# Output projections of token tiles 0 and 1 run inside the last HGRN unit, with norms, transposes and routing in another order

### What does this kernel compute?

```python
def _mixer(h, w_in, b_in, w_out, lb, hg_norm, sinks, rel_bias):
    ...
    o_rec = _hgrn2(hq, hf, hi, hg, lb, hg_norm)
    o_att = _swa_sink_attention(...)
    return jnp.concatenate([o_rec, o_att], axis=-1) @ w_out

# in reference():
h = _layer_norm(x) * (1.0 + sc1) + sh1
mix = _mixer(h, ...)
x = _layer_norm(ALPHA * x + gt1 * mix, ln1_g[l], ln1_b[l])
h = _layer_norm(x) * (1.0 + sc2) + sh2
ffn = _hier_moe(h, w_group[l], b_group[l], w_sub[l], b_sub[l], w1[l], w3[l], w2[l])
# in _hier_moe:
g_logits = (xt @ w_group + b_group)
_, g_sel = lax.top_k(g_logits, 1)
e_logits = (xt @ w_sub + b_sub).reshape(T, N_GROUPS, EXPERTS_PER_GROUP)
...
top_v, top_i = lax.top_k(e_logits, TOP_K)
```

### What does the change do?

The projections of token tiles 0 and 1 (32 products) are issued in the last period, in the quarters where z stood in the others (`EARLY_AT` says how many in each of the 12 steps). They use banks 0 and 1, and ScalarE copies each finished half, unscaled, into the tile's place in `x2`, an array that holds the input of z until then and is not used by the recurrence after it. VectorE takes tiles 0 and 1 from there. TensorE goes on with tiles 2 and 3 without waiting for the last head, and waits for it at tile 4. The transposes and routings stand at other places between the projections, and ScalarE evacuates the transposes of a tile up to two tiles later. The load of expert weights that waited for the last projection still does.

```diff
@@ -39,6 +39,7 @@
 QW = D // Q4
 NE = 32
 SETS = 3
+EARLY = 2
 MAX_BLOCKS = 2 * T // BLK + NE
 MAX_EXPERT = T // BLK
 AHEAD = [18, 20, 1, 14, 24, 4, 11, 27, 5, 21, 3, 19, 13, 7, 26, 2, 15, 10, 28, 8, 17, 0, 16, 12, 23, 9, 6, 22, 25]
@@ -252,6 +253,7 @@
             sem("mix_done"), sem("mix_read"), [sem("xr_in0"), sem("xr_in1")], sem("r_in"), sem("n2_ready"),
             [sem("n2_out0"), sem("n2_out1")], sem("t2_done"), sem("t2_evac"), sem("rt_done"), sem("rt_read"))
         pads_ready, rows_out = sem("pads_ready"), sem("rows_out")
+        early_done, early_out = sem("early_done"), sem("early_out")
         rexp_in, rexp_out, onehots, ranked, slots_ready, table_done, table_ready, plan_ready, order_ready = (sem(n) for n in (
             "rexp_in", "rexp_out", "onehots", "ranked", "slots_ready", "table_done", "table_ready", "plan_ready", "order_ready"))
         w1_in, w3_in, w2_in = ([sem(f"{n}_in{b}") for b in range(3)] for n in ("w1", "w3", "w2"))
@@ -355,7 +357,7 @@
             sp.wait_ge(z_done, Z_ALL)
             load_gate_up(0, slice(0, 1))
-            sp.wait_ge(mix_done, NT)
+            sp.wait_ge(mix_done, NT - EARLY)
             load_down(0, slice(0, 1))
             load_gate_up(1, slice(1, 2))
             load_down(1, slice(1, 2))
@@ -596,6 +598,11 @@
                 act.wait_ge(ms_done, u + 1)
                 link(nc.scalar.activation(rms, bank(7), ACT.Ln, bias=eps))
                 nc.scalar.activation(rms, rms, ACT.Exp, scale=-0.5).then_inc(rms_ready, 1)
+
+            def take_early(t):
+                for half in range(2):
+                    act.wait_ge(early_done, 2 * t + half + 1)
+                    nc.scalar.activation(x2[:, t, half * HALF:(half + 1) * HALF], bank(half), ACT.Copy).then_inc(early_out, 1)
             act.wait_ge(y_cleared, 16 * NT)
             for period in range(UNITS + 1):
@@ -627,11 +634,15 @@
                         act.wait_ge(kdt_done, u + 1)
                         nc.scalar.activation(kdT, bank(2), ACT.Copy).then_inc(kdt_evac, 1)
                     elif part3 == 1:
-                        for lv in (4, 5):
-                            exp_level(u, lv)
+                        exp_level(u, 4)
+                        if period == UNITS:
+                            take_early(0)
+                        exp_level(u, 5)
                     else:
                         act.wait_ge(ho_done, u + 1)
                         nc.scalar.activation(sq, bank(6), ACT.Square).then_inc(sq_ready, 1)
+                        if period == UNITS:
+                            take_early(1)
             rms_root(UNITS - 1)
@@ -646,13 +657,7 @@
             act.dma_start(wr[:, :, NG:36], w_sub[0].rearrange("(p k) n -> p k n", p=P)).then_inc(r_in, 16)
             act.dma_start(br[:, 0:NG], b_group.broadcast_to([P, NG])).then_inc(r_in, 16)
             act.dma_start(br[:, NG:36], b_sub.broadcast_to([P, NE])).then_inc(r_in, 16)
-            for t in range(NT):
-                root(0)
-                root(1)
-                act.wait_ge(n2_ready, t + 1)
-                act.dma_start(n2_d[t * P * Q4:(t + 1) * P * Q4, :].rearrange("(p q) c -> p (q c)", q=Q4), rbuf[t % 2]).then_inc(n2_out[t % 2], 16)
-                if t + 2 < NT:
-                    act.dma_start(xr[t % 2], x[0, (t + 2) * P:(t + 3) * P, :]).then_inc(xr_in[t % 2], 16)
+            def evac_norm(t):
                 act.wait_ge(t2_done, t + 1)
                 if t >= 2:
                     act.wait_ge(rt_done, t - 1)
@@ -660,6 +665,19 @@
                     last = nc.scalar.activation(h2T[t % 2][:, half * HALF:(half + 1) * HALF], bank(4 + half), ACT.Copy)
                 last.then_inc(t2_evac, 1)
                 nc.scalar.activation(x2[:, t, :], x2[:, t, :], ACT.Copy, scale=ALPHA).then_inc(x2_scaled, 1)
+
+            for t in range(NT):
+                if t >= 2:
+                    evac_norm(t - 2)
+                if t == NT - 1:
+                    evac_norm(t - 1)
+                root(0)
+                root(1)
+                act.wait_ge(n2_ready, t + 1)
+                act.dma_start(n2_d[t * P * Q4:(t + 1) * P * Q4, :].rearrange("(p q) c -> p (q c)", q=Q4), rbuf[t % 2]).then_inc(n2_out[t % 2], 16)
+                if t + 2 < NT:
+                    act.dma_start(xr[t % 2], x[0, (t + 2) * P:(t + 3) * P, :]).then_inc(xr_in[t % 2], 16)
+            evac_norm(NT - 1)
             act.wait_ge(rexp_in, 1)
             nc.scalar.activation(gexp, gexp, ACT.Exp).then_inc(rexp_out, 1)
@@ -1051,13 +1069,16 @@
             dve.wait_ge(pads_ready, 1)
             dve.wait_ge(r_in, 16 * 9)
             for t in range(NT):
-                dve.wait_ge(mix_done, t + 1)
+                if t < EARLY:
+                    dve.wait_ge(early_out, 2 * t + 2)
+                else:
+                    dve.wait_ge(mix_done, t - EARLY + 1)
                 dve.wait_ge(xr_in[t % 2], 16 * (t // 2 + 1))
                 if t >= 2:
                     dve.wait_ge(n2_out[t % 2], 16 * (t // 2))
                     dve.wait_ge(t2_done, t - 1)
                 r = rbuf[t % 2]
-                V.tensor_tensor(r, bank(2 * (t % 2), 2), gt1, ALU.mult).then_inc(mix_read, 1)
+                V.tensor_tensor(r, x2[:, t, :] if t < EARLY else bank(2 * (t % 2), 2), gt1, ALU.mult).then_inc(mix_read, 1)
                 dve.wait_ge(mix_read, t + 1)
                 link(V.scalar_tensor_tensor(r, xr[t % 2], ALPHA, r, ALU.mult, ALU.add))
                 normalise(r, x2[:, t, :], 0)
@@ -1434,12 +1455,33 @@
             pe.wait_ge(v_evac, NT)
             pe.wait_ge(o_evac, 16)
+            wo = [slot(s).rearrange("p (m n) -> p m n", m=4) for s in (0, 3)]
+            EARLY_M = (4, 5, 6, 7, 0, 1, 2)
+            EARLY_AT = (3, 3, 3, 3, 2, 2, 0, 3, 3, 3, 3, 4)
+            early_steps = iter([(t, half, m) for t in range(EARLY) for half, m in
+                                [(0, m) for m in EARLY_M] + [(1, m) for m in EARLY_M] + [(0, 3), (1, 3)]])
+
+            def mix_step(t, half, m):
+                if m == EARLY_M[0] and t:
+                    pe.wait_ge(early_out, 2 * (t - 1) + half + 1)
+                if m == 3:
+                    pe.wait_ge(head_out, UNITS - 1)
+                step = M(bank(half), lhsT=mixT[:, m, t * P:(t + 1) * P], rhs=wo[m // 4][:, m % 4, half * HALF:(half + 1) * HALF],
+                         start=(m == EARLY_M[0]), stop=(m == 3))
+                if m == 3:
+                    step.then_inc(early_done, 1)
+
             for name in ("hf", "hq", "hg"):
                 arrived(pe, name)
             for period in range(UNITS + 1):
                 u = period - 1
                 for part3 in range(3):
                     z = Z0 + 3 * period + part3
+                    if period == UNITS and part3 == 0:
+                        arrived(pe, "wo0")
+                        pe.wait_ge(piece_in[3], 16 * 8)
+                        z_free(Z_ALL)
+                        z_free(Z_ALL + 1)
                     if period < UNITS:
                         z_free(z)
                         st = view(("hf", "hq", "hg")[part3])[:, :, (period // 2) * P:(period // 2 + 1) * P]
@@ -1449,6 +1491,10 @@
                         if u < 0:
                             continue
                         step = 4 * part3 + quarter
+                        if period == UNITS:
+                            for _ in range(EARLY_AT[step]):
+                                t, half, m = next(early_steps)
+                                mix_step(t, half, m)
                         if step == 0 and u:
                             mean_square(u - 1)
                         elif step == 1:
@@ -1468,12 +1514,6 @@
             mean_square(UNITS - 1)
-            pe.wait_ge(head_out, UNITS)
-            pe.wait_ge(o_evac, 16)
-            arrived(pe, "wo0")
-            pe.wait_ge(piece_in[3], 16 * 8)
-            wo = [slot(s).rearrange("p (m n) -> p m n", m=4) for s in (0, 3)]
-
             def transpose_norm(t):
                 pe.wait_ge(n2_ready, t + 1)
                 if t:
@@ -1490,18 +1530,38 @@
                              start=(k == 0), stop=(k == KD - 1))
                 last.then_inc(rt_done, 1)
-            for t in range(NT):
-                if t >= 2:
+            pe.wait_ge(early_out, 2 * EARLY)
+            for t in range(EARLY, NT):
+                if t >= EARLY + 2:
                     pe.wait_ge(mix_read, t - 1)
+                if t == NT // 2:
+                    pe.wait_ge(head_out, UNITS)
                 for half in range(2):
                     for m in range(8):
                         last = M(bank(2 * (t % 2) + half), lhsT=mixT[:, m, t * P:(t + 1) * P],
                                  rhs=wo[m // 4][:, m % 4, half * HALF:(half + 1) * HALF], start=(m == 0), stop=(m == 7))
-                    if half == 0 and t >= 2:
-                        route(t - 2)
+                    if half == 0:
+                        if t == 4:
+                            route(0)
```

(20 more changed lines are left out.)

### What does the profiler show before the change?

How to read it: one execution, slowest core, us unless ns; L and a number is a source line. 1 busy time by engine, 2 the same in 40 slices (tenths; PEclk the granted TensorE clock), 3 DMA queues, 4 the chain that set the end, 5 groups by cost and what they waited for, 6 DMA issues and landing times.

```text
span 1446.2 us, 35790 instructions
## 1 busy us (share of the span) xinstructions
PE 1193.1 (83%) x15274; PEld 789.6 (55%) x15275; DVE 635.8 (44%) x1555; ACT 234.5 (16%) x467; POOL 134.7 (9%) x207
## 2 busy tenths in 40 slices
PE   5899999989999997899956888877766867887663
PEld 2435455535555555545535767755654755675431
DVE  4656466615566666268883222211121211222137
ACT  1200033223444444011110000000000000000012
POOL 0000100000000000000001111111110111111144
PEclk9998999989999998699967999988997988999967
DMA  9856500030000004311185897999999999979963
GB/s 324 300 191 232 211 23 0 1 116 0 1 1 1 0 25 151 106 59 59 58 321 182 327 373 285 368 343 372 366 341 354 371 343 368 367 278 358 358 235 131
DMA packets 99017, 300.09 MB, mean 208 GB/s; under 512 B 8778, under 2 KB 20202, under 8 KB 98844
## 3 DMA queue, kind: packets, MB, share of 16 engines
q1 hardware_dynamic: 72784, 250.62, 46.1%
q10 hardware_dynamic: 18428, 23.69, 4.8%
q0 software_dynamic: 7760, 25.18, 4.7%
HBM read 275.33 MB, written 24.13 MB: 207 GB/s over the span
## 4 chain that ended last, share of the span: by engine, by line
PE 52%; DMA 32%; DVE 9%; ACT 2%; issue 2%; SPq 1%; ACTq 1%; POOL 0%; DVEq 0%; POOLq 0%
DMA ring<-in_w 20%; PE ps L1291 13%; DMA area<-in_w 10%; PE ps L1498 8%; PE ps L1539 6%; PE ps L1423 4%; PE ps L1550 4%; PE ps L1367 3%; PE ps L1257 2%; PE ps L1318 2%; PE ps L1344 1%; PE ps L1426 1%; PE ps L1401 1%; DMA ring<-in_ada_w 1%; PE ps L1489 1%
## 5 line engine op out<-in xcount | busy, mean ns | idle before, releaser
L1291 PE MATMUL ps<-hx,ring 128*128 128x512 f32 x544 | 261.7, 621 | 5.0 <-DVE hx L821 4.2
L1539 PE MATMUL ps<-ring,area 128*32 128x128 f32 x6400 | 198.4, 283 | 36.6 <-DMA ring<-in_w 30.0
L1539 PEld LDWEIGHTS ps<-ring,area 128*32 128x32 f32 x6400 | 187.0, 115 | 52.4 <-DMA ring<-in_w 30.9
L1550 PE MATMUL ps<-ring,area 128*32 128x256 f32 x1600 | 108.6, 417 | 65.2 <-DVE area L1161 35.9
L1291 PEld LDWEIGHTS ps<-hx,ring 128*128 128x128 f32 x544 | 101.1, 197 | 108.6 <-issue 107.7
L1159 DVE TENSOR_TENSOR area<-area,ps 128x64 f32<-128x64 f32 x156 | 31.4, 201 | 282.0 <-PE ps L1539 278.2
L1166 DVE TENSOR_TENSOR area<-ps,area 128x256 f32<-128x256 f32 x78 | 33.1, 424 | 198.3 <-PE ps L1550 141.2
L1498 PE MATMUL ps<-ring 128*128 128x512 f32 x256 | 115.7, 608 | 2.9 <-DVE ring L934 2.9
L684 ACT ACTIVATE area<-ps 128x128 f32<-128x128 f32 x78 | 21.6, 277 | 590.2 <-PE ps L1539 543.5
L1550 PEld LDWEIGHTS ps<-ring,area 128*32 128x32 f32 x1600 | 60.2, 118 | 101.0 <-issue 85.7
L1539 PE MATMUL ps<-area 128*32 128x128 f32 x3584 | 109.7, 281 | 6.5 <-DMA area<-in_w 6.4
(11 more groups left out here) (262 smaller groups left out, 1329.0 us busy)
## 6 DMA issues: line engine op xcount, KB each, us to landing
ring<-in_w SPq DMA_DIRECT2D x66, 2048.0 KB, 13.2
area<-in_w SPq DMA_DIRECT2D x30, 2048.0 KB, 13.5
ring<-in_ada_w SPq DMA_DIRECT2D x12, 2048.0 KB, 10.1
ring<-in_w_in SPq DMA_DIRECT2D x5, 2048.0 KB, 9.0
y_d<-area ACTq DMA_DIRECT2D x78, 128.0 KB
y_d<-area POOLq DMA_DIRECT2D x8, 512.0 KB, 13.3
area<-in_x ACTq DMA_DIRECT2D x8, 512.0 KB, 4.0
n_d<-area ACTq DMA_DIRECT2D x8, 512.0 KB, 2.9
```

The source lines that it names most:

```text
L1291: last = M(bank(z % 2), lhsT=stationary[:, k], rhs=hT[:, k, half * HALF:(half + 1) * HALF], start=(k == 0), stop=(k == KD - 1))
L1539: last = M(o[g * BLK:(g + 1) * BLK, 0:P], lhsT=xT[:, k * BLK:(k + 1) * BLK], rhs=W[:, k, g * P:(g + 1) * P], start=(k == 0), stop=(k == KD ...
L1550: last = M(bank(6)[q * BLK:(q + 1) * BLK, 0:QW], lhsT=hidT[:, k * BLK:(k + 1) * BLK], rhs=w2v[:, k, q * QW:(q + 1) * QW], start=(k == 0), ...
```

### How long did it take before?

| what | value |
|---|---|
| time, median of 3 | 1447.72 us |
| the profiled execution | 1448.12 us, its span 1446.2 us |
| TensorE matmul busy | 1193.1 us (83%) |
| VectorE busy | 635.8 us (44%) |
| ScalarE busy | 234.5 us (16%) |
| last unit alone on the engines, by the chain of waits | 561.7 to 600.9 us |
| projections, norms and routing, by the same chain | 600.9 to 753.3 us |
| granted TensorE clock 550 to 570, 570 to 590, 590 to 610, 610 to 630 us | 0.90, 0.50, 0.57, 1.00 |
| TensorE busy in 570 to 590 us | 14.54 us |
| VectorE busy in 630 to 650, 650 to 670 us | 13.53, 17.11 us |

### What did the forecast say?

Bound by a VectorE, ScalarE and TensorE ping-pong in the last unit, then TensorE and VectorE; VectorE's start at 627.2 us plus 127 us ends at 754.4 us, plus 1 us in all: 1449 us, range 1443 to 1455.

### Did it help?

The kernel now needs 0.6% more time.

The changed kernel takes 1455.95 us (median of 4 runs, 1454.44 to 1456.82) against 1446.75 us beside it: a ratio of 1.006 (95% interval 1.0045 to 1.0075). The forecast was 1449 us, with 1443 to 1455 as its range. The profiled execution has a span of 1453.2 us against 1446.2.

The account below looks back on a forecast made before the run.

Parts of the forecast that it names:

- The delay of the head: Last HGRN unit: 27.8 us of early products plus 12.5 us of its own work bring the last head 9.5 us later.
- The start of VectorE: Start of the norms: their constants load behind the last head, so VectorE starts 16.8 us behind it, at 627.2 us.
- From there it is fed without a gap: Norm stage: VectorE runs eight norms of 12.25 us and eight routings of 3.6 us without waits, 127 us.
- What is behind: Expert stage behind the routing: it moves with the end of the routing, with no change of its own.
- The sum: Whole kernel: the 8 us of waits removed between tiles are paid back by VectorE's late start, plus 1 us in all.
- The clock: Start of the last unit: TensorE's clock stays low after a 3 us gap, adding about 4 us; slower overall 0.28.
- The strongest way to the other side: Last unit: early products slip into real gaps, head only 4 us late, time 1443 us; faster overall 0.2.

### Why was the prediction wrong?

The main cause of the slowdown is the later end of the last HGRN unit. TensorE works its products in order, the 32 early products stand between the unit's own, and the head that the norms' constants wait for comes 50.2 us behind the start of the unit instead of 39.1. With 28 of the 32 left out it came at 38.9 us. The earlier projections were to bring back 8.1 us by a norm stage without waits; they brought 1.2 us, because two routings stood in TensorE's order ahead of the two halves of the last projection and waited for ScalarE. With those routings moved behind it, the time fell from a ratio of 1.006 to 1.0025; with that and only one tile early, to 0.999 (0.9977 to 1.0003).

- **The delay of the head.** Forecast 9.5 us, measured 11.1. The forecast had TensorE wait for the last gate to leave its bank, then work 27.8 us of early products and the unit's own work in one piece, with a tail of square, mean and root behind. That held for 32 products: TensorE waited 3.56 us for the gate, and the chain then runs through it almost alone. The sum missed two things: the first six records ran at half clock, 4.51 us instead of 2.6, and TensorE waited 0.85 us for the evictions of tile 0. The rest of it was about 1 us too high.
- **The start of VectorE.** Forecast 16.8 us behind the head, measured 15.8, as the DMA issues took a little less. The two errors nearly cancel, which is luck: forecast 65.5 us behind the start of the unit (627.2 - 561.7), measured 66.0. That the loads of the norms' constants behind the head bind the start was right; before, the constants and the first projection arrived almost together.
- **The step that failed: "From there it is fed without a gap".** The sum set 127 us for eight norms and eight routings; the stage took 133.9. VectorE stood 7.09 us before tile 7. TensorE had been free for tile 7 from 705.2 us, but the routing of tile 4, next in its order, waited 6.02 us for ScalarE, which takes the transposes of tile 4 only after it has stored the norm of tile 5. The routing of tile 5, between the halves of tile 7, waited in the same way for the store of tile 6's norm (725.0 us). It waited 1.34 us only, but it is the stop that ended last: the second half of tile 7 could start at 728.4 us and not before. The forecast added up the engines' work and did not follow which wait stands ahead of each piece in the order of TensorE and of ScalarE. With the two routings behind tile 7 the stage took 128.2 us, and 127.8 with one early tile besides: within about 1 us, the 127 was the right figure for an order that isn't in the way. The Trainium skill, "PSUM — Partial Sum Buffer", section "Engine vs sequencer instructions", says that ScalarE's queue is strictly first in, first out, and that matmuls complete in program order; the trace agrees, as tile 7 waited 6.02 us behind a routing that it doesn't need.
- **What is behind.** Forecast no change from the end of the routing to the end of the kernel; measured 1.6 us more in the trace. 0.8 us of it is the table of slots (5.05 us in the chain, 4.25 before), whose records ran longer at half clock, 0.4 us the first gather, and 0.5 us lie in the experts. With one early tile and the routings behind tile 7 it was 0.5 us, so it isn't a fixed price of the change.
- **The sum.** Forecast: +9.0 for VectorE's start, -8.1 for the stage of norms and routings, 0 behind, so +1 (the end of the stage it gives, 754.4 us, is 0.2 above its own 627.2 + 127). Measured: +9.5, -1.2, +1.6, so +9.9 in the trace from the start of the unit, and +9.2 in the medians.
- **The rivals.** The clock was named as a risk of 4 us at the unit's start; it took 1.9 us there, and the granted clock was then 1.00 to the end of the unit. Keeping TensorE busy in later gaps with products that nobody reads gave the first half of tile 4 back 2.3 us and the time nothing: the ratio was 1.0092, VectorE's wait for tile 7 grew to 10.44 us, and the routing ended 3.1 us later. In the changed kernel no half clock stands in that wait: the second half of tile 7 took 7.11 us at a granted clock of 1.00. The strongest way to the other side, that the products slip into the unit's gaps and the head is only 4 us late, didn't happen with 32 of them; with 16 in the first six steps the head was 45.0 us behind the start, 6 us late.

What stays open: why the second 16 products cost 5.2 us and not more or less. The traces show two parts that offset 13.9 us of products, the waits for VectorE's states and grams that run at full clock instead of half, but no run tells them apart. No run moved one routing alone, put ScalarE's old order back, or freed the loads of the constants from the late head, which is what makes the head's delay VectorE's delay.

### What carries over to other kernels?

Work moved forward into an engine's idle time is free only where the idle time is; here the unit's critical path runs in turn through the engine that was filled and two others. 16 products moved the end of the unit by 5.9 us, 32 by 11.1, and that end gates the loads of the next stage. When a reordering is costed, walk each engine's order and ask what the piece ahead waits for: an evacuation that is allowed to be late on one engine becomes a stop for the next engine's queue, in front of work that was ready. And when a change makes two moves, test them apart: 5.7 us of the norm stage hung here on the place of two routings, and not on the early products.

### What did the runs show of the hardware?

The half clock falls where TensorE waits and makes short waits dearer. In the last unit of the kernel before, a gram of 8 records takes 1.97 us with the granted clock at 0.50 in 570 to 590 us; with the early products between them the granted clock is 1.00 in the same window and the gram takes 1.00 us in the timeline. This is one part of why 27.8 us of added products lengthened the unit by 11.1 us only. In the norm stage the wait of 6.02 us was followed by 3.63 us for a routing that takes 1.87 at full clock. The Trainium skill, "TensorE: Matmul & The Clock Gate", section "What's actually happening", gives two levels, 1.2 and 2.4 GHz, chosen by how busy TensorE has been; by that, the pairs 1.97 and 1.00 and 3.63 and 1.87 are the two levels, and the trace agrees.

VectorE's wait for tile 7 was not fixed, and it grew where TensorE came earlier to the routing of tile 5 and waited longer for ScalarE. TensorE's wait there, the second half of tile 7 behind it, and VectorE's wait for the tile were:

| kernel | TensorE's wait, us | second half of tile 7, us | VectorE's wait, us |
|---|---|---|---|
| the change | 1.34 | 7.11 | 7.09 |
| one early tile | 1.95 | 8.81 | 8.80 |
| 28 early products left out | 2.73 | 9.58 | 10.46 |
| TensorE kept busy in earlier gaps | 3.84 | 9.40 | 10.44 |

In the last two the routing itself also took longer, 2.89 and 3.06 us instead of 1.98. In all four the routing started 2.89 us behind the start of VectorE's last norm step of tile 6, which ScalarE's evacuation follows; only the clock behind the wait differed.

And the issue of two small DMAs on ScalarE's queue took longer than their size suggests: 4.90 us for `w_sub` of 128 KB and 3.06 us for `b_group` of 2 KB, where the loads of 512 KB ahead of them took 0.33 to 0.69 us each. The two are about half of the 15.8 us between the head and VectorE's start.
